# Each weight slab fetched by two transfers of 64 partitions, one behind the other

### What does this kernel compute?

```python
mod = (silu(c) @ w_mod + b_mod).reshape(bsz, 6, d)          # 1024 x 6144
h = modulate(rmsnorm(x, g_mix), shift1, scale1)
u_a, v_a, x_b, bg_c, cg_c, h_c, gate_logits = split_cols(h @ w_in)   # 1024 x 6144
y_a = gmlp_branch(gelu(u_a), gelu(v_a), ...) @ w_pa          # each w_p?: 512 x 1024
y_b = pool_branch(x_b, pool_w, pool_scale) @ w_pb
y_c = conv_branch(bg_c, cg_c, h_c, conv_w) @ w_pc
g = sigmoid(gate_logits).reshape(bsz, seq, 3, d)
merged = g[:, :, 0] * y_a + g[:, :, 1] * y_b + g[:, :, 2] * y_c
x = x + gate1 * (merged @ w_o)                               # 1024 x 1024
h = modulate(rmsnorm(x, g_ffn), shift2, scale2)
a, b = split(h @ w_13)                                       # 1024 x 5632
x = x + gate2 * ((silu(a) * b) @ w_2)                        # 2816 x 1024
return rmsnorm(x, g_final)
```

### What was edited?

Each slab's one `dma_start` becomes two with the same columns: first partitions 0 to 63, then 64 to 127, both on SyncE's queue and with the same semaphore. Each adds 16, so `landed` asks for 32 for each use of a slot. The rows, their sizes and their order in HBM stay as they are.

```diff
         def landed(kind, b, k):
 
             n = slab_of[kind, b, k]
-            return s_land[n % RING], 16 * (n // RING + 1)
+            return s_land[n % RING], 32 * (n // RING + 1)
...
-                sp.dma_start(raw[:, n % RING, k % KS * NB:(k % KS + rows) * NB], src).then_inc(s_land[n % RING], 16)
+                for at_p in (slice(0, P // 2), slice(P // 2, P)):
+                    sp.dma_start(raw[at_p, n % RING, k % KS * NB:(k % KS + rows) * NB], src[at_p])\
+                        .then_inc(s_land[n % RING], 16)
```

### What did one profiled run look like?

One profiled execution on the slowest core, in us unless ns is written; L12 is line 12 of the kernel. 1 busy time (PEld: TensorE's weight loads), 2 busy tenths in 40 slices (PEclk: granted clock), 3 DMA queues, 4 the chain that ended last, 5 costly groups with the idle time before them and its releaser, 6 DMA issues.

```text
span 300.5 us, 2694 instructions; the slowest of 8 cores (297.7 to 300.5 us)
## 1 busy us (share of the span) xinstructions
PE 217.5 (72%) x870; PEld 147.0 (49%) x870; DVE 225.3 (75%) x316; ACT 149.0 (50%) x194; POOL 19.0 (6%) x29
## 2 busy tenths in 40 slices
PE   4130097597978846679977349369999998979883
PEld 1130044245444434567756338248878655646542
DVE  0667717639177496989787698798999887889875
ACT  3000235051330507369974542646999787877710
POOL 2010100000003001020004000300000000010000
PEclk9985579689797995769999859758999999999997
DMA  7999999999999999999999999999999999999981
GB/s 180 306 330 357 332 346 342 339 344 340 348 347 301 342 338 338 341 339 347 342 333 348 346 344 317 321 330 344 333 354 337 330 336 332 318 327 330 330 269 35
DMA packets 14848, 97.00 MB, mean 323 GB/s; under 512 B 1649, under 2 KB 1905, under 8 KB 4210
## 3 DMA queue, kind: packets, MB, share of 16 engines
q1 hardware_dynamic: 14832, 96.82, 96.2%
q10 hardware_dynamic: 2, 0.01, 0.0%
HBM read 96.56 MB, written 0.26 MB: 322 GB/s over the span
## 4 chain that ended last, share of the span: by engine, by line
DMA 61%; DVE 16%; PE 15%; ACT 3%; issue 2%; POOL 1%; SPq 1%; ACTq 0%; DVEq 0%
DMA raw<-in_w_in 21%; DMA raw<-in_w 21%; DMA raw<-in_w_p 10%; DMA raw<-in_w_mod 9%; PE bank L774 8%; DVE raw L476 6%; DVE w_lo L513 6%; PE bank L738 3%; PE bank L799 3%; ACT w_hi L390 2%; POOL rstd L346 1%; ACT halves L406 1%; DVE part L588 1%; SPq L310 1%; PE bank L725 0%
## 5 line engine op out<-in xcount | busy, mean ns | idle before, releaser
L513 DVE TENSOR_TENSOR w_lo<-raw,w_hi 128x1024 fp32r<-128x1024 f32 x117 | 140.3, 1229 | 42.2 <-ACT w_hi L390 41.5
L390 ACT ACTIVATE w_hi<-raw 128x1024 fp32r<-128x1024 f32 x117 | 120.4, 1053 | 81.0 <-DMA raw<-in_w_in 57.6
L774 PE MATMUL bank<-w_hi,h_hl 128*128 128x512 f32 x168 | 77.5, 461 | 26.5 <-DVE w_lo L513 23.0
L774 PE MATMUL bank<-w_lo,h_hl 128*128 128x512 f32 x168 | 71.7, 426 | 0.0
L476 DVE SCALAR_TENSOR_TENSOR raw<-raw,c_act 128x1024 f32<-128x1024 f32 x48 | 57.2, 1236 | 12.7 <-DMA raw<-in_w_mod 12.5
L774 PEld LDWEIGHTS bank<-w_hi,h_hl 128*128 128x128 f32 x168 | 35.0, 208 | 45.9 <-issue 25.1
L738 PE MATMUL bank<-raw,h 128*128 128x512 f32 x64 | 36.3, 731 | 24.8 <-ACT h L380 17.8
L774 PEld LDWEIGHTS bank<-w_lo,h_hl 128*128 128x128 f32 x168 | 35.2, 209 | 6.3 <-issue 0.2
L738 PEld LDWEIGHTS bank<-raw,h 128*128 128x128 f32 x64 | 14.8, 238 | 44.2 <-issue 39.4
L799 PEld LDWEIGHTS bank<-stack,halves 128*128 128x128 f32 x232 | 31.0, 198 | 6.5 <-ACT halves L406 4.5
L799 PE MATMUL bank<-stack,halves 128*128 128x64 f32 x232 | 30.6, 277 | 1.6 <-ACT halves L406 1.4
(11 more groups left out here) (109 smaller groups left out, 122.8 us busy)
## 6 DMA issues: line engine op xcount, KB each, us to landing
raw<-in_w SPq DMA_DIRECT2D x27, 1024.0 KB, 23.9
raw<-in_w_in SPq DMA_DIRECT2D x24, 1024.0 KB, 30.1
raw<-in_w_mod SPq DMA_DIRECT2D x22, 1024.0 KB, 28.0
raw<-in_w_p SPq DMA_DIRECT2D x6, 1024.0 KB, 29.7
raw<-in_w SPq DMA_DIRECT2D x12, 512.0 KB, 9.0
raw<-in_w_o SPq DMA_DIRECT2D x4, 1024.0 KB, 30.1
raw<-in_w_mod SPq DMA_DIRECT2D x4, 512.0 KB, 9.8
early<-in_early SPq DMA_DIRECT2D x1, 721.0 KB, 12.1
```

The lines of the kernel that those rows point to most:

```text
L390: nc.scalar.activation(w_hi[:, (p - 1) % SPLIT_RING, 0:rows * NB], weight("split", b, k, rows), ACT.Copy)\
L513: nc.vector.tensor_tensor(w_lo[:, at_i, 0:rows * NB], weight("split", b, k, rows), w_hi[:, at_i, 0:rows * NB].bitcast(fp32), ALU.subtract) ...
L774: ins = nc.tensor.matmul(total[b % 2][:, :], stationary(b, k0 + k), w[:, at_i, k * NB:(k + 1) * NB], start=i == 0 and k == 0 and w is w_hi ...
```

### How fast was the old version?

| what | value |
|---|---|
| time, median of 3 runs | 301.65 us (300.98 to 302.32) |
| the profiled execution's own time | 301.71 us |
| its span | 300.5 us, slowest of 8 cores (297.7 to 300.5) |
| VectorE busy | 225.3 us (75%) |
| TensorE busy | 217.5 us (72%) |
| ScalarE busy | 149.0 us (50%) |
| weight loads of TensorE | 147.0 us (49%), beside the matmuls |
| HBM read | 96.56 MB, 322 GB/s over the span |

### What was expected?

The weight stream was taken to bound the kernel. With a third of its work colliding, 1.33 / 1.056 x 284.5 us of stream + 16 us of start and tail = 375 us, range 303 to 475.

### Did it help?

Slower: a run takes 40.5% more time than it did.

| | before | changed |
|---|---|---|
| time, median (lowest to highest) | 301.81 us (300.98 to 302.32), 4 runs | 434.84 us (423.54 to 445.42), 4 runs |
| the profiled execution's own time, its span | 301.71 us, 300.5 us | 444.0 us, 442.8 us |
| TensorE / VectorE / ScalarE busy | 217.5 / 225.3 / 149.0 us | 262.1 / 227.7 / 149.9 us |

The change makes the kernel 1.405 times as slow (95% interval 1.400 to 1.410), which is 301.81 x 1.405 = 424 us.

A forecast was written before the change was run, and what follows sets the result against it.

The forecast's parts named there:

- The stream bounds the kernel; what it loses is added to the time: Weight stream, 7.5 to 292 us: any loss of rate lengthens some 284.5 us; the other 16 us stay.
- The number of issues matters little: SyncE's queue: 230.3 us of waits leave room for 99 more issues; only first slabs may come some tenths later.
- A share f of the work that collides, at half the path's rate: DMA writes into one 64-partition half: the stream takes (1 + f) x 338/357 of its time.
- The engines drift apart, so that only a third of the work collides, 375 us: DMA engines run down their lists without waiting, so some write in each half: 375 us; with two thirds colliding, 465 us.
- a full collision: Weight stream with all engines' work colliding in one half: 1.89 x 284.5 + 16 = 555 us.
- The strongest way to the other side, the engines falling into opposite halves at once: DMA lists drift into opposite halves, or writes have room: no loss, 302 us; chance of within 0.5% 0.14.

### Why the kernel became slower, and what the prediction had right and wrong

**The main cause.** Each slab came in two transfers, one to partitions 0 to 63 and one to 64 to 127, so that the 16 DMA engines write into one half of the partitions at a time. The stream by itself shows them almost in step (they end their parts of a transfer within 0.6 to 1.2 us, of 2.4 us); in the changed kernel they are looser (at least 1.4 to 2.2 us, of 2.3 us). There the stream of weights runs at two thirds of its rate: 219 GB/s in place of 323 over the span, the median 8 KB row in 613 ns in place of 309. The stream bounds the kernel from start to end, so the whole loss shows: 1.405 times the time (1.400 to 1.410), 424 us. That the pairing of the partitions does it, and not the number or the width of the transfers, is shown: with each slab still in two transfers of 64 partitions, but first the even ones and then the odd ones, the kernel took 307.02 us beside 305.48 us for the kernel before. That the engines share something on the write side of a half is the author's reading of the doubled row time (309 to 613 ns); no run shows such a thing by itself. With all computation left out, a stream that always wrote to partitions 0 to 63 took 473.3 us and one that read the same rows but wrote to the halves in turn took 443.4 us, so the place of writing counts; but from there to 291.4 us with whole transfers of 128 partitions the order of reading from HBM changes too, and no run parts the two. Three transfers for each slab, the middle one (32 to 95) with partitions in both halves, still took 413.2 us, so partitions in both halves are not enough by themselves, and the reason is open.

**"The stream bounds the kernel; what it loses is added to the time": right.** The busy digit of the DMA engines was 9 in nearly all slices before and after. With all computation left out, the stream of 128-partition transfers took 291.4 us beside 300.7 us for the whole kernel.

**"The number of issues matters little": right.** It was argued from SyncE's 230 us of waiting. The kernel with even and odd partitions has the same 198 issues as the changed one and cost 0.6% (0.35 to 0.85%), about 2 us. The issues of `w_in` in the changed kernel's profile grew to 2.4 us, most likely as an effect of the full list ahead of them.

**"A share f of the work that collides, at half the path's rate": borne out in size, not in kind.** No run shows a path of a half, or its rate, which this term of the sum takes as given. What the runs show in its place: the stream without computation, kept in partitions 0 to 63, took 473.3 us, against 291.4 us for all 128, with the median 8 KB row at 652 ns against 309 and the mean at 648 against 384. That it is writing alone that costs this is not shown.

**"The engines drift apart, so that only a third of the work collides, 375 us": this step was mis-sized.** The forecast's range of 303 to 475 us held the result, but it was wide, and the likeliest case was some 50 us too low. Two terms were wrong, and one hid part of the other. The share that collides was put at 0.33. On a scale from 0 for the whole stream without computation (291.4 us) to 1 for the one kept in the lower half (473.3 us), the one with the halves in turn (443.4 us) stands at 0.84. Its engines change halves almost together: the 16 of them end their parts of one transfer within 0.6 to 1.2 us, and a transfer takes 2.4 us. That engines run down their lists without waiting for each other does hold in the kernel before: their 16 reports for a slab are 2.4 to 3.1 us apart (medians of the eight cores), and in 29 to 61% of the slabs, by core, some engine reported for the next slab before the last one had reported for this. In the changed kernel that was so in 16 to 51%, in the stream with the halves in turn in 0 to 10%. Against that, a full collision was priced too high, at 1.89 times the stream's time (555 us for the kernel), since the sum took the best slice's 357 GB/s for the full rate of engines that don't collide, and halved it. (It also put the mean rate of the stream at 338 GB/s, where the slices give some 335; that changes it by 1%.) The streams give 473.3 / 291.4 = 1.62 times, or 1.62 x 284.5 + 16 = 478 us, where 284.5 us is the forecast's stretch of the stream and 16 us its start and tail. A row that meets no collision is faster than that: 8 KB in 309 ns is 8,192 B / 309 ns = 26.5 GB/s for an engine, an estimate of 424 GB/s for 16. With the measured price, a share of 0.33 gives 360 us and one of 0.84 gives 449 us. The measured 424 us lie between and answer to a share of 0.70. So the changed kernel escapes more often than its bare stream does. That fits its looser step (the 16 engines end their parts at least 1.4 to 2.2 us apart), and stalls of the computation may be the reason, but that was not tried.

**The strongest way to the other side, the engines falling into opposite halves at once: did not happen.** Under 350 ns were 71% of the 8 KB rows before and 0.2% after. The rate creeps up from 218 to 246 GB/s over the changed kernel's span, but it starts from near full collision.

### What carries over to other kernels?

Where a kernel is bound by its weight stream, don't cut a transfer into the lower and the upper 64 partitions, not even back to back in one queue: it took 1.405 times as long here, and in the stream by itself the engines changed halves almost in step (within 0.6 to 1.2 us, of 2.4 us a transfer). If a tile must be cut by partitions, cut it so that each part is spread over the same range as the whole (even and odd cost 0.6%); a part with 32 partitions on either side of the middle did not do (413.2 us). And when the busy share is 9 tenths before and after, look at the time of a single packet and at GB/s: here the median row went from 309 to 613 ns with the lower and upper halves, and stayed at 309 ns where only the number of transfers was doubled.

### What was not expected of the hardware?

- With the halves in turn, the engines didn't spread out by themselves. Over 440 us of stream without computation the rate stayed at 215 to 221 GB/s from the second slice to the last few, and the 16 engines ended their parts of a transfer within 0.6 to 1.2 us of each other.
- A transfer of 64 partitions is not slow as such: with 64 even and then 64 odd ones the stream ran at 318 GB/s over the span.
- Two transfers of all 128 partitions with rows of 4 KB cost 7.2% (6.7 to 7.7%). Their typical packet was no slower per byte (159 ns for 4 KB), only the mean was (208 ns against half of 389), while the DMA busy share stayed at 9 tenths in nearly all slices. The engines also came apart, with the 32 reports of a slab spread over 8.3 us, against 4.6 us in the changed kernel. What lengthens that tail was left open.
- The 4-byte packets, one for each engine and transfer, are nearly free: a median of 9 ns in the kernel before and 18 ns in the changed one, where (99 x 2 x 18 ns) is under 4 us of an engine's time.
